# Two matmuls per weight tile instead of three: the weights' high half times both halves of the operand side by side

## The diff under test

`in_two_sums` replaces `thirds` for the tiles `ya` and `yb` 0 to 6, `oa` and `ob` 0 to 7, `wo` 1 to 6 and `d0`, `d1`, `d2` 0 to 6. For each 128 input features it issues one matmul of the high weights with 512 columns, the operand's high and low half side by side, into the two halves of a bank, and one of the low weights with the 256 high columns into the first half. The two halves of the bank are two sums; `add_to_x` adds the second to `x` with an instruction of its own, waits for it, and then adds the first as before. The operands' halves become two parts of one allocation, at the same addresses, so that one access pattern spans both. For `f` 4 to 7 and `i` 0 to 3 each of the three matmuls now takes both token sets (own and context) as 512 columns, instead of three per token set. The remaining tiles keep three matmuls of 256 columns.

```diff
+        def pair_at(name, kib, kib2, tiles):
+
+            first, gap = min(kib, kib2), int(abs(kib2 - kib) * 256)
+            size = gap + tiles * T
+            whole = at(name, first, [size], F32R)
+
+            def part(kib):
+                n = int((kib - first) * 256)
+                return whole[:, n:n + tiles * T].rearrange("p (k t) -> p k t", t=T)
+
+            return part(kib), part(kib2), lambda k: bass.AP(tensor=whole, offset=k * T, ap=[[size, P], [gap, 2], [1, T]])
+
         def sem(name):
...
         ga = at("ga", W, [KT, T])
-        ya_hi = at("ya_hi", W, [KT, T], F32R)
+        ya_hi, ya_lo, ya_both = pair_at("ya_halves", W, W + 48, KT)
         conv = at("conv", W + 8, [KT, T])
...
         gb = at("gb", W + 16, [KT, T])
-        yb_hi = at("yb_hi", W + 24, [KT, T], F32R)
-        yb_lo = at("yb_lo", W + 40, [KT, T], F32R)
-        ya_lo = at("ya_lo", W + 48, [KT, T], F32R)
+        yb_hi, yb_lo, yb_both = pair_at("yb_halves", W + 24, W + 40, KT)
         LB = 4
...
         win = [at("win0", W + 68, [16, PW]), at("win1", W + 73, [16, PW])]
-        y_hi = at("y_hi", W + 78, [16, T], F32R)
+        y_hi, y_lo, y_both = pair_at("y_halves", W + 78, W + 97.25, 16)
         vr1 = at("vr1", W + 94, [T])
...
         h1_lo = at("h1_lo", W + 105.25, [KT, T], F32R)
-        y_lo = at("y_lo", W + 97.25, [16, T], F32R)
         yt = at("yt", W + 16, [4, 2, T])
...
         t2 = at("t2", W + 68, [KT, T])
-        h2o_hi = at("h2o_hi", W + 36, [KT, T], F32R)
-        h2o_lo = at("h2o_lo", W + 44, [KT, T], F32R)
-        h2c_hi = at("h2c_hi", W + 52, [KT, T], F32R)
-        h2c_lo = at("h2c_lo", W + 60, [KT, T], F32R)
+        h2 = at("h2", W + 36, [2, 2, KT, T], F32R)
+        h2o_hi, h2o_lo, h2c_hi, h2c_lo = (h2[:, n // 2, n % 2] for n in range(4))
         Lg = at("Lg", W, [2, HEADS, 2, T])
...
         ob_hi, ob_lo = at("ob_hi", W + 24, [HEADS, T], F32R), at("ob_lo", W + 28, [HEADS, T], F32R)
-        m_hi, m_lo = at("m_hi", W + 60, [KT, T], F32R), at("m_lo", W + 88, [KT, T], F32R)
+        m_hi, m_lo, m_both = pair_at("m_halves", W + 60, W + 88, KT)
         mt = at("mt", W + 96.25, [2, 2, 2, T])
...
         h3_hi, h3_lo = at("h3_hi", W + 16, [KT, T], F32R), at("h3_lo", W + 24, [KT, T], F32R)
-        ff_hi, ff_lo = at("ff_hi", W + 32, [FT, T], F32R), at("ff_lo", W + 54, [FT, T], F32R)
+        ff_hi, ff_lo, ff_both = pair_at("ff_halves", W + 32, W + 54, FT)
         v4 = at("v4", W + 76, [2, T])
...
+            def in_two_sums(name, t, hi, both, tiles=KT, first=True, last=True, ready=None):
+
+                wh, wl = split_weights(name, t)
+                o = bank_of(name, t) if first else psum_of(name, t)
+                sums = o[:].rearrange("p (n t) -> p n t", n=2)
+                for k in range(tiles):
+                    if ready is not None:
+                        pe.wait_ge(ready[0], ready[1] + k + 1)
+                    pe.matmul(sums, wh[:, k, :], both(k), start=(first and k == 0), stop=False, skip_group_check=True)
+                    mm = pe.matmul(o[:, 0:T], wl[:, k, :], hi(k), start=False, stop=(last and k == tiles - 1),
+                                   skip_group_check=True)
+                mm.then_inc(tile_done, 1)
+
             def side_by_side(tiles, hi, lo, ready, take=True, last=True):
...
             for t in range(4):
-                thirds("ya", t, *ya, last=False, ready=(ya_ready, 0) if t == 0 else None)
+                in_two_sums("ya", t, ya[0], ya_both, last=False, ready=(ya_ready, 0) if t == 0 else None)
             for t in range(4):
-                thirds("yb", t, *yb, first=False, ready=(yb_ready, 0) if t == 0 else None)
+                in_two_sums("yb", t, yb[0], yb_both, first=False, ready=(yb_ready, 0) if t == 0 else None)
             for t in range(4, KT):
-                thirds("ya", t, *ya, last=False)
+                if t < KT - 1:
+                    in_two_sums("ya", t, ya[0], ya_both, last=False)
+                else:
+                    thirds("ya", t, *ya, last=False)
             for t in range(4, KT):
-                thirds("yb", t, *yb, first=False)
+                if t < KT - 1:
+                    in_two_sums("yb", t, yb[0], yb_both, first=False)
+                else:
+                    thirds("yb", t, *yb, first=False)
...
                 for t in range(t0_, t0_ + 4):
-                    thirds("oa", t, lambda k: y_hi[:, k, :], lambda k: y_lo[:, k, :], last=False,
-                           ready=(y_ready, 0) if t == 0 else None)
+                    in_two_sums("oa", t, lambda k: y_hi[:, k, :], y_both, last=False, ready=(y_ready, 0) if t == 0 else None)
                 for t in range(t0_, t0_ + 4):
-                    thirds("ob", t, lambda k: y_hi[:, KT + k, :], lambda k: y_lo[:, KT + k, :], first=False,
-                           ready=(y_ready, KT) if t == 0 else None)
+                    in_two_sums("ob", t, lambda k: y_hi[:, KT + k, :], lambda k: y_both(KT + k), first=False,
+                                ready=(y_ready, KT) if t == 0 else None)
...
                 o = bank_of(name, t)
-                for s in range(2):
-                    hi, lo = both[s]
-                    for k in range(KT):
-                        mm = three(o[:, s * T:(s + 1) * T], wh[:, k, :], wl[:, k, :], hi[:, k, :], lo[:, k, :], k == 0,
-                                   k == KT - 1)
+                for k in range(KT):
+                    mm = three(o[:].rearrange("p (n t) -> p n t", n=2), wh[:, k, :], wl[:, k, :], h2[:, :, 0, k, :], h2[:, :, 1, k, :],
+                               k == 0, k == KT - 1)
                 mm.then_inc(tile_done, 1)
...
             mm.then_inc(tile_done, 1)
-            for t in range(1, KT):
-                thirds("wo", t, lambda k: m_hi[:, k, :], lambda k: m_lo[:, k, :])
+            for t in range(1, KT - 1):
+                in_two_sums("wo", t, lambda k: m_hi[:, k, :], m_both)
+            thirds("wo", KT - 1, lambda k: m_hi[:, k, :], lambda k: m_lo[:, k, :])
             h3 = (lambda k: h3_hi[:, k, :], lambda k: h3_lo[:, k, :])
...
                 for n, name in enumerate(("d0", "d1", "d2")):
-                    thirds(name, t, lambda k: ff_hi[:, n * KT + k, :], lambda k: ff_lo[:, n * KT + k, :],
-                           tiles=min(KT, FT - n * KT), first=(n == 0), last=(n == 2),
-                           ready=(ff_ready, n * KT) if t == 0 else None)
+                    part = {"tiles": min(KT, FT - n * KT), "first": n == 0, "last": n == 2,
+                            "ready": (ff_ready, n * KT) if t == 0 else None}
+                    if t < KT - 1:
+                        in_two_sums(name, t, lambda k: ff_hi[:, n * KT + k, :], lambda k: ff_both(n * KT + k), **part)
+                    else:
+                        thirds(name, t, lambda k: ff_hi[:, n * KT + k, :], lambda k: ff_lo[:, n * KT + k, :], **part)
             two_chunks(px[0], sq5, 8, 6 * KT)
...
                 xt = x[:, t, :]
+                if t < KT - 1 and (name, t) != ("wo", 0) or name == "ob":
+                    S.do(v.scalar_tensor_tensor(out=xt, in0=psum_of(name, t)[:, T:2 * T], scalar=gate[:, t:t + 1], in1=xt,
+                                                op0=ALU.mult, op1=ALU.add))
+                    S.sync()
                 v.scalar_tensor_tensor(out=xt, in0=psum_of(name, t)[:, 0:T], scalar=gate[:, t:t + 1],
...
```

## What the kernel has to compute

```python
# first block, two layers (second_block follows on its output)
out_x, _ = even_mixer(hx, h_ctx, pe)       # ... concatenate([y_a, y_b]) @ w_out     (2048 -> 1024: "ya", "yb")
x = x + gate[:, None] * out_x
out_x = odd_mixer(hx, po, True)            # ... (y * silu(g)) @ w_out               (2048 -> 1024: "oa", "ob")
x = x + gate[:, None] * out_x
# second block
pc = hc @ w_in[l][:, :CTX_STATE_COLS]      # context tokens:  f_f, f_b ("f"), i_in ("i")
p  = hx @ w_in[l]                          # own tokens: the same columns, then q, og, u, v, ga, gb
merged = sigmoid(ga) * (o_a @ w_pa) + sigmoid(gb) * (o_b @ w_pb)
x = x + gate * (merged @ w_o)              # 1024 -> 1024: "wo"
x = x + gate * ((silu(a) * b) @ w_down)    # 2816 -> 1024: "d0", "d1", "d2"
```

## The kernel as it stood

| what | value |
|---|---|
| time, median of 3 runs | 904.7 us (904.64 to 906.99) |
| span of the profiled execution | 903.1 us |
| TensorE matmuls | 884.7 us busy (98%), 7132 instructions |
| TensorE weight loads | 829.2 us busy (92%) |
| VectorE | 710.0 us busy (79%) |
| ScalarE | 504.7 us busy (56%) |
| GpSimd | 142.2 us busy (16%) |
| HBM read | 188.60 MB, 210 GB/s over the span |
| chain that ended last | TensorE 75%, VectorE 14%, ScalarE 4%, issue 3%, DMA 2% |

### One profiled run, no edit

The page is one execution under the profiler, slowest core; times in us unless marked ns, Lnnn a source line. Parts: engine busy times, 40 slices in busy tenths (PEclk is TensorE's granted clock), DMA queues, the critical chain, the costliest instruction groups (busy, mean ns, idle before and its releaser), DMA issues.

```text
span 903.1 us, 17404 instructions
## 1 busy us (share of the span) xinstructions
PE 884.7 (98%) x7132; PEld 829.2 (92%) x7132; DVE 710.0 (79%) x1033; ACT 504.7 (56%) x727; POOL 142.2 (16%) x254
## 2 busy tenths in 40 slices
PE   8999999999999999999999999999999999999996
PEld 6688776689999999989999999999999999999995
DVE  5689667989888999968569975797987998765543
ACT  5474888997845455225554465483535644444441
POOL 0003864710021001300211100300001000000000
PEclk9999999999999999999999999999999999999998
DMA  9946987885776677866638844555556567666661
GB/s 365 388 144 216 306 271 222 280 274 181 214 276 210 230 262 269 293 215 201 184 103 292 303 128 142 178 173 187 155 180 181 172 204 255 187 185 183 196 204 52
DMA packets 55295, 195.45 MB, mean 216 GB/s; under 512 B 7856, under 2 KB 7984, under 8 KB 53808
## 3 DMA queue, kind: packets, MB, share of 16 engines
q1 hardware_dynamic: 39600, 147.73, 50.4%
q0 software_dynamic: 15616, 46.61, 15.2%
HBM read 188.60 MB, written 1.05 MB: 210 GB/s over the span
## 4 chain that ended last, share of the span: by engine, by line
PE 75%; DVE 14%; ACT 4%; issue 3%; DMA 2%; POOL 1%; DVEq 0%; SPq 0%; ACTq 0%; POOLq 0%
PE ps L582 22%; PE ps L584 21%; PE ps L583 21%; DVE w_lo L1415 4%; PE ps L756 3%; PE ps L685 2%; PE px L674 2%; ACT w_hi L980 1%; DVE win L1429 1%; DVE dump L1788 1%; DMA x<-in_xT 1%; DMA raw<-in_stream 1%; DVE li L1429 1%; PE px L861 1%; DVE li L1614 1%
## 5 line engine op out<-in xcount | busy, mean ns | idle before, releaser
L1415 DVE TENSOR_TENSOR w_lo<-raw,w_hi 128x1024 fp32r<-128x1024 f32 x232 | 280.5, 1226 | 83.9 <-ACT w_hi L980 83.3
L980 ACT ACTIVATE w_hi<-raw 128x1024 fp32r<-128x1024 f32 x232 | 242.7, 1055 | 110.8 <-DMA raw<-in_stream 110.0
L582 PE MATMUL ps<-h_hi,w_hi 128*128 128x256 f32 (+1 forms) x864 | 256.0, 296 | 6.2 <-DVE w_lo L1415 2.8
L583 PE MATMUL ps<-h_lo,w_hi 128*128 128x256 f32 (+1 forms) x864 | 251.4, 291 | 0.0
L584 PE MATMUL ps<-h_hi,w_lo 128*128 128x256 f32 (+1 forms) x864 | 251.3, 291 | 0.0
L582 PEld LDWEIGHTS ps<-h_hi,w_hi 128*128 128x128 f32 x864 | 165.3, 191 | 16.6 <-issue 5.7
L583 PEld LDWEIGHTS ps<-h_lo,w_hi 128*128 128x128 f32 x864 | 165.4, 191 | 3.5 <-issue 1.2
L584 PEld LDWEIGHTS ps<-h_hi,w_lo 128*128 128x128 f32 x864 | 165.4, 191 | 2.7
L459 POOL DMA_DIRECT2D modw<-in_mod_w x80 | 42.8, 536 | 391.6 <-DVE modw L1449 250.1
L582 PE MATMUL ps<-h2o_hi,w_hi 128*128 128x256 f32 x352 | 101.5, 288 | 0.0
L584 PE MATMUL ps<-h2o_hi,w_lo 128*128 128x256 f32 x352 | 99.6, 283 | 0.0
(11 more groups left out here) (353 smaller groups left out, 1856.6 us busy)
## 6 DMA issues: line engine op xcount, KB each, us to landing
raw<-in_stream SPq DMA_DIRECT2D x252, 512.0 KB, 3.8
modw<-in_mod_w POOLq DMA_DIRECT2D x80, 512.0 KB, 5.7
m<-in_mod_w SPq DMA_DIRECT2D x8, 1024.0 KB, 19.5
shifts<-upad POOLq DMA_DIRECT2D x128, 35.5 KB, 4.7
c_row<-in_c_rows SPq DMA_DIRECT2D x3, 512.0 KB, 7.6
ctxT<-in_ctxT SPq DMA_DIRECT2D x1, 1024.0 KB, 4.9
x<-in_xT SPq DMA_DIRECT2D x1, 1024.0 KB, 7.1
ctx2T<-in_ctx2T SPq DMA_DIRECT2D x1, 1024.0 KB, 6.5
```

Of the source, the lines that this page charges most:

```text
L582: pe.matmul(o, wh, hi, start=start, stop=False)
L583: pe.matmul(o, wh, lo, start=False, stop=False)
L980: act.activation(w_hi[split[0] % HI_RING][:], raw[n % RING][:], ACT.Copy).then_inc(w_hi_ready, 1)
L1415: v.tensor_tensor(w_lo[n % RING][:], raw[n % RING][:], w_hi[split[0] % HI_RING][:].bitcast(F32), ALU.subtract).then_inc(w_lo_ready, 1)
```

## On the chip

About level: a run takes 0.37% more time than it did.

The changed kernel takes 909.4 us (median of 7 runs, 907.14 to 910.47) beside 904.99 us for the kernel before in the same runs: a ratio of 1.0037, 95% interval 1.0021 to 1.0053. By the medians it is 4.4 us slower; the forecast was 7.3 us faster.

What follows compares the result with a forecast made beforehand. TensorE, busy for 98% of the span, was taken to bound the kernel: 8.6 us saved by 634 fewer matmuls, less up to 0.6 and up to 1 us, net about 7.3 us, so 897.4 us, between 895.4 and 901.0.

Steps and rivals of the forecast that it cites:

- the adds fit into VectorE's idle time: 28 adds to `x`, 14 to 15 us of VectorE: nearly all fit, as it idles 1.89 us a tile at the end of `ob`.
- simply wait for TensorE: In the stages that the change touches, the other engines wait for TensorE or for tiles that it frees.
- The price of the late add: Last tile of `ob`: its second add falls behind TensorE's last matmul, ahead of the statistics; up to 0.6 us, partly covered.
- The price of a merged matmul: Two matmuls merged into one save 240.0 - 226.4 = 13.6 ns; 442 products with two sums give 6.0 us.
- The count of matmuls: 442 fewer in the products with two sums and 192 fewer in `f` and `i`: 634 matmuls, 8.6 us together.
- the 2.6 forecast: `f` and `i`: three matmuls fewer in each of 64 products, 192 in all, save 2.6 us.
- The 1 us that the prediction took back there: Behind `f` and `i` VectorE has little slack before idling 4.26 us for ScalarE: up to 1 us of 2.6 lost.
- The other side: VectorE falls behind where adds meet weight splitting and modulation rows; all 14 us land on the path, 910 us; slower: 0.05.

## Review

### Why the prediction was wrong

**The main cause.** The change adds the second half of a bank to `x` with 28 instructions of its own, and these second adds cost 8.65 us, more than the shorter matmuls give. With the 28 adds left out of the changed kernel it took 902.3 us beside 907.4 for the one before; with a second add put into the old kernel, which had none of the new matmuls, it took 914.95. By the lengths of TensorE's stages, 5.5 us of matmuls are saved, 0.9 are lost as TensorE now reaches the two statistics (the sums of squares of `x` behind `yb` and behind `ob`) earlier and waits for them longer, and 8.65 are lost to the adds: about 4.0 us more, and 4.4 by the timed runs.

**The step that failed: the adds fit into VectorE's idle time.** The prediction saw VectorE idle for 1.89 us a tile at the end of `ob` and counted that as room. The trace names what ended that idle time: ScalarE's rounding of a weight tile. That rounding came after the squares of the `x` tile that VectorE had just added, so add, squares, rounding, low half and next add followed one another in a loop. Its turn, 3.51 us, was already longer than the 2.88 us in which TensorE made a tile; by the last tile the add lagged by some 2 us, just hidden by the next stage. So the other engines did not simply wait for TensorE in that stage, as the prediction had it. One more add made the turn 4.04 us, and the lag grew to 5.6 us (TensorE done with `ob` at 460.0 us, last add at 465.6). The idle time per turn stayed at 1.9 us. The test: with the weight's low half taken three tiles ahead instead of four at `ob`, the same work on every engine, the loop is cut, a turn falls to 2.83 us, and the whole changed kernel takes 903.28 us beside 906.38 for the one before. The Trainium skill, "Perfetto Trace Analysis", section "Optimization Strategy", asks for the same reading: for the gaps of the engine in question, find the semaphore that it waits for and the instruction that updates it, and work out how that dependency can start sooner or complete faster. Here VectorE was made to depend on a rounding done one tile sooner, and the stages from `oa` to `i` became 6.7 us shorter than in the change, 0.9 more than the adds had cost there.

**The price of the late add was put at 0.6 us, from one add behind the last tile.** The adds of all tiles count, as each delays the next. The late statistics alone cost 3.9 us behind `ob` and 1.6 behind `yb`. PSUM banks that the adds freed late cost another 1.3 us in `ya` and `yb` and 1.2 in `oa` and `ob`. At `yb` part of it is plain load: in the first four tiles VectorE, with a modulation row to make for each, took 3.73 us a tile against TensorE's 2.83, idle for only 0.36 of them; in the last four it was the loop again, 3.6 us a turn with 1.5 idle. How much of the 2.9 us there belongs to the load and how much to the loop was not separated.

**The price of a merged matmul was too high for most of them.** The prediction took 13.6 ns for each matmul that goes, 6.0 us for the 442 products with two sums, from runs of 512-column matmuls and runs of 256-column ones. Where a 512-column and a 256-column matmul take turns, the pair took 353 ns and not 346.4 at `ya`, `yb`, `oa`, `ob` and `d`; the stages gave 3.0 us without the adds' waits (0.76 at `ya` and `yb`, 0.87 at `oa` and `ob`, 0.33 at `wo`, 1.02 at `d`). At `wo` some pairs showed 346 ns in the changed kernel's profile, and 353 with the same code and addresses in four of the five other profiles that have them. The Trainium skill, "TensorE: Matmul & The Clock Gate", section "Back-to-back issue gap", gives for a single matmul at the full clock a gap of its columns at 2.4 GHz plus 2.5 ns, and sets this apart from a stream in which weight loads take turns with matmuls; for 256 columns an estimate by that formula is 109 ns. The trace, which is such a stream, differs with 120.0 ns. So there is more to save by merging than by that formula: an estimate by it, 2.5 ns for each of 634 matmuls, is 1.6 us, and the stages gave 5.5.

**What held.** The count of matmuls held, and so did `f` and `i`: 2.54 us saved of the 2.6 forecast, where all three matmuls of a product have 512 columns. The 1 us that the prediction took back there for VectorE's chain did not come; 0.65 us was lost there in the change for another reason, the clock. It was granted at 0.50 after TensorE's wait for the statistics, and the first matmuls of the second `f` tile followed each other at 0.22 us instead of 0.12.

**The other side.** The prediction did name VectorE falling behind as the way to a slower kernel, with 910 us, and gave it a chance of 0.05. It had the engine right and the mechanism half: the 14 us of added work cost 8.65 us, mostly through a loop across two engines and not through a full engine. That 910 lies next to the measured 909.4 is luck: it sets 14 us lost against 8.6 saved, and the runs showed 8.65 and 0.9 lost against 5.5 saved.

### What to carry to other kernels

Idle time of an engine is room only if what ends it does not depend on that engine's own last result: follow the releaser of the gap one turn back, and if it comes back to the same engine, add the turn up and compare it with the pace of the engine that bounds the kernel. A turn that is already longer than that pace has no slack, however idle its engines look; here the price of lengthening it was paid in every turn, and what had piled up came due at the next step that needed all of `x`. The cure can be cheap: a lookahead chosen so that no step waits for work that is queued behind its own result.

### What the runs showed of the hardware

A 512-column matmul in a run of its kind started every 226.4 ns and a 256-column one every 120.0, which makes 346.4 for the two, but in turn they took 353 ns in nearly all stages. The profile of the change has 346 in ten pairs of `wo`; with the halves of `d`'s operand moved as far apart as those of `wo`, ten pairs took 354 at `d` and 353 at `wo`, where nothing had moved. So the operand's addresses do not set it; what does stays open.

After waits of 1.08 and 2.23 us with two short matmuls between them, TensorE's granted clock fell to half, 1.2 GHz. The second wait ended at 467.06 us; by windows of the kernel after (us; busy time and instructions of TensorE's matmuls, weight loads, VectorE, ScalarE and GpSimd; granted clock; DMA):

```profile
464.00:466.00 2.00, 0.70 (x2) 0.30 (x2) 1.97 (x3) 0.00 (x0) 0.07 (x1) 1.00 0.43 159
466.00:468.00 2.00, 0.94 (x3) 0.77 (x4) 0.09 (x1) 0.91 (x3) 0.00 (x0) 0.82 0.00 0
468.00:469.20 1.20, 1.20 (x5) 0.93 (x4) 0.72 (x2) 0.27 (x1) 0.00 (x0) 0.50 0.00 0
469.20:470.00 0.80, 0.80 (x4) 0.71 (x3) 0.08 (x1) 0.14 (x1) 0.00 (x0) 0.50 0.00 0
470.00:471.00 1.00, 1.00 (x8) 1.00 (x7) 0.52 (x2) 0.42 (x1) 0.00 (x0) 0.66 0.00 0
471.00:472.00 1.00, 1.00 (x11) 1.00 (x10) 1.00 (x1) 0.00 (x0) 0.00 (x0) 1.00 0.00 0
```

From 471 us on it was full again. The changed kernel with the weight's low half taken three tiles ahead at `ob` had neither of these two waits, and the rest of `f` and `i` took 66.76 us instead of 67.41.
